# Moving operands stored as two parts, even and odd tokens, and read alternately, in a two-layer float32 encoder

### What does this kernel compute?

```python
for i in range(DEPTH):                      # DEPTH = 2
    hn = _rms(h, norm_mix[i])
    if i % 2 == 0:   # neighbourhood attention beside a bidirectional mLSTM
        h = h + _even_mixer(hn, ab_w_in[j], ..., ab_w_out[j])
    else:            # bidirectional gated linear attention
        h = h + _odd_mixer(hn, c_w_in[j], ..., c_w_out[j])
    h = h + _conv_ffn(_rms(h, norm_ffn[i]), ffn_w_up[i], ffn_conv_w[i], ffn_conv_b[i], ffn_w_down[i])
return h[:, N_META:]

def _conv_ffn(h, w_up, conv_w, conv_b, w_down):
    u = h @ w_up                            # 2048 -> 2 x 5632
    ...                                     # three taps along the tokens
    return (jax.nn.silu(g) * val) @ w_down  # 5632 -> 2048
```

### What does the change do?

The tiles that hold the split activations, `act_hi`, `act_lo` and `g_both`, get another axis: a row of 272 tokens is now the 136 even tokens and behind them the 136 odd ones. All that writes them (ScalarE and VectorE) reads its source with a step of two, through `parted`, and writes the two parts. TensorE reads each moving operand with the part as the innermost axis: token 0 from the even part, token 1 from the odd part, and so on, so products and their results keep the order of tokens. The down projections of the second layer lose `wide` and become three products of 256 columns, with one addition of VectorE for each group.

```diff
@@ add, the down projections
             add(f"down{layer}{part}", ffn_w_down[layer], full if nt == 16 else [4, 4, 3, 3], 4, "resid",
-                row0=f0, t0=down_t0, mid=True, wide=down_t0 == META)
+                row0=f0, t0=down_t0, mid=True)
@@ tiles
-        act_hi = sb("act_hi", [P, KT, T], F32R)
-        act_lo = sb("act_lo", [P, KT, T], F32R)
+        act_hi = sb("act_hi", [P, KT, 2, T // 2], F32R)
+        act_lo = sb("act_lo", [P, KT, 2, T // 2], F32R)
...
-        g_both = sb("g_both", [P, MT, 2, T], F32R, at=zone)
-        g_hi, g_lo = g_both[:, :, 0, :], g_both[:, :, 1, :]
+        g_both = sb("g_both", [P, MT, 2, 2, T // 2], F32R, at=zone)
+        g_hi, g_lo = g_both[:, :, 0, :, :], g_both[:, :, 1, :, :]
...
+        def parted(ap):
+
+            dims = [list(v) for v in ap.ap]
+            step, n = dims.pop()
+            return bass.AP(ap.tensor, ap.offset, dims + [[step, 2], [2 * step, n // 2]])
@@ ScalarE, the high part of normalised activations (and of the mixers' outputs alike)
-                A(act_hi[:, k, :], h[:, k, :], ACT.Copy, scale=vec[:, v0 + k:v0 + k + 1]).then_inc(S("x_hi"), 1)
+                A(act_hi[:, k, :, :], parted(h[:, k, :]), ACT.Copy, scale=vec[:, v0 + k:v0 + k + 1]).then_inc(S("x_hi"), 1)
@@ VectorE, evacuation
                     hh = h[:, bass.ds(i * (2 * g["ng"]) + 2 * grp, 2), t0:T]
-                    if g.get("wide"):
-                        link(V.tensor_tensor(hh, banks, hh, ALU.add))
-                        banks = ps[:, 2 * pair:2 * pair + 2, T - t0:2 * (T - t0)]
                     V.tensor_tensor(hh, banks, hh, ALU.add).then_inc(S("bank_free"), 1)
...
-                    high.append(chain.mark(V.tensor_copy(g_hi[:, bass.ds(i * 2 + m, 1), o0:T], gp[:, m:m + 1, o0:T])))
+                    high.append(chain.mark(V.tensor_copy(g_hi[:, bass.ds(i * 2 + m, 1), :, o0 // 2:], parted(gp[:, m:m + 1, o0:T]))))
...
-                    ins = V.tensor_tensor(g_lo[:, k, o0:T], gp[:, m:m + 1, o0:T], g_hi[:, k, o0:T].bitcast(F32), ALU.subtract)
+                    ins = V.tensor_tensor(g_lo[:, k, :, o0 // 2:], parted(gp[:, m:m + 1, o0:T]),
+                                          g_hi[:, k, :, o0 // 2:].bitcast(F32), ALU.subtract)
...
-                per = 7 if g["evac"] == "conv" else g["ng"] if g.get("wide") else 0
+                per = 7 if g["evac"] == "conv" else 0
@@ VectorE, the low part of normalised activations (and of the mixers' outputs alike)
-                V.scalar_tensor_tensor(act_lo[:, k, :], h[:, k, :], vec[:, v0 + k:v0 + k + 1], act_hi[:, k, :].bitcast(F32),
+                V.scalar_tensor_tensor(act_lo[:, k, :, :], parted(h[:, k, :]), vec[:, v0 + k:v0 + k + 1], act_hi[:, k, :, :].bitcast(F32),
                                        ALU.mult, ALU.subtract).then_inc(S("act_ready"), 1)
@@ TensorE
+                def moving(x_, kk):
+
+                    return x_[:, kk, :, t0 // 2:].rearrange("p a b -> p b a")
...
-                            o2 = ps[:, 2 * (grp % 2) + m, :].rearrange("p (a b) -> p a b", a=2)
...
-                                if g.get("wide"):
-                                    mm(o2, wh, g_both[:, kk, :, t0:T], start=(c == 0 and k == 0), stop=False)
-                                else:
-                                    mm(o, wh, xh[:, kk, t0:T], start=(c == 0 and k == 0), stop=False)
-                                    mm(o, wh, xl[:, kk, t0:T], start=False, stop=False)
-                                ins = mm(o, wl, xh[:, kk, t0:T], start=False, stop=end)
+                                mm(o, wh, moving(xh, kk), start=(c == 0 and k == 0), stop=False)
+                                mm(o, wh, moving(xl, kk), start=False, stop=False)
+                                ins = mm(o, wl, moving(xh, kk), start=False, stop=end)
```

More of the change, by code:

```diff
@@ L757, in even @@
                         act.wait_ge(S("na_stored"), hd + 1)
-                        A(act_hi[:, 8 + hd, :], ntmp[:, hd % 4, :], ACT.Copy).then_inc(S("x_hi"), 1)
+                        A(act_hi[:, 8 + hd, :, :], parted(ntmp[:, hd % 4, :]), ACT.Copy).then_inc(S("x_hi"), 1)
                     n = at_tick(t, NA0 + 1, 1, NA_UNITS)
@@ L770, in even @@
                         act.wait_ge(S("ml_made"), k + 1)
-                        A(act_hi[:, k, :], y_ml[:, k, :], ACT.Copy).then_inc(S("x_hi"), 1)
+                        A(act_hi[:, k, :, :], parted(y_ml[:, k, :]), ACT.Copy).then_inc(S("x_hi"), 1)
                     yield
@@ L871, in high @@
                 act.wait_ge(S("used"), 8 * (G["gl_out0"]["it0"] - 1) + 5 + k // 4)
-                A(act_hi[:, k, Q0:T], o_tile(k)[:, Q0:T], ACT.Copy).then_inc(S("x_hi"), 1)
+                A(act_hi[:, k, :, Q0 // 2:], parted(o_tile(k)[:, Q0:T]), ACT.Copy).then_inc(S("x_hi"), 1)
             decay = decays()
@@ L1155, in low @@
                 dve.wait_ge(S("x_hi"), 24 + hd + 1)
-                V.tensor_tensor(act_lo[:, 8 + hd, :], ntmp[:, hd % 4, :], act_hi[:, 8 + hd, :].bitcast(F32),
+                V.tensor_tensor(act_lo[:, 8 + hd, :, :], parted(ntmp[:, hd % 4, :]), act_hi[:, 8 + hd, :, :].bitcast(F32),
                                 ALU.subtract).then_inc(S("act_ready"), 1)
@@ L1210, in even @@
                         dve.wait_ge(S("x_hi"), KT + k + 1)
-                        V.tensor_tensor(act_lo[:, k, :], y_ml[:, k, :], act_hi[:, k, :].bitcast(F32),
+                        V.tensor_tensor(act_lo[:, k, :, :], parted(y_ml[:, k, :]), act_hi[:, k, :, :].bitcast(F32),
                                         ALU.subtract).then_inc(S("act_ready"), 1)
@@ L1317, in low_gla @@
                 dve.wait_ge(S("x_hi"), 64 + k + 1)
-                V.tensor_tensor(act_lo[:, k, Q0:T], o_tile(k)[:, Q0:T], act_hi[:, k, Q0:T].bitcast(F32),
+                V.tensor_tensor(act_lo[:, k, :, Q0 // 2:], parted(o_tile(k)[:, Q0:T]), act_hi[:, k, :, Q0 // 2:].bitcast(F32),
                                 ALU.subtract).then_inc(S("act_ready"), 1)
```

### Where does the old version spend its time?

One profiled execution on the slowest core, in us unless ns is written; L12 is line 12 of the kernel. 1 busy time (PEld: TensorE's weight loads), 2 busy tenths in 40 slices (PEclk: granted clock), 3 DMA queues, 4 the chain that ended last, 5 costly groups with the idle time before them and its releaser, 6 DMA issues.

```text
span 2568.4 us, 50438 instructions
## 1 busy us (share of the span) xinstructions
PE 2529.5 (98%) x19301; PEld 2432.8 (95%) x19301; DVE 1672.4 (65%) x2301; ACT 1198.2 (47%) x1540; POOL 152.8 (6%) x186
## 2 busy tenths in 40 slices
PE   8999999999999999999999899999999999999999
PEld 6998998999999999999999888999999899989998
DVE  5446796576655665566565777576767667666674
ACT  4344645454433444344358545444544444434443
POOL 0000011200000000000000456100000000000000
PEclk9999999999999999999999999999999999999999
DMA  6544455555555555555555333456565555565654
GB/s 179 173 138 124 125 149 127 168 164 171 178 179 168 174 171 176 167 188 170 173 164 150 109 92 99 125 180 194 167 196 180 189 181 175 186 192 176 194 182 154
DMA packets 430508, 420.25 MB, mean 164 GB/s; under 512 B 26066, under 2 KB 428284, under 8 KB 430364
## 3 DMA queue, kind: packets, MB, share of 16 engines
q1 hardware_dynamic: 416448, 415.29, 51.8%
q10 hardware_dynamic: 13932, 3.17, 1.1%
HBM read 416.31 MB, written 2.10 MB: 163 GB/s over the span
## 4 chain that ended last, share of the span: by engine, by line
PE 87%; DVE 6%; ACT 3%; issue 2%; ACTq 1%; POOL 1%; DMA 0%; DVEq 0%
PE ps L1408 27%; PE ps L1406 24%; PE ps L1407 24%; PE ps L1404 6%; DVE w_lo L916 2%; PE ps L1629 2%; ACT w_hi L536 1%; PE ps L1474 1%; PE ps L1473 1%; PE ps L1454 1%; DVE gl_e L1249 0%; DVE rt L1113 0%; DVE rt L1121 0%; PE ps L1475 0%; PE ps L1621 0%
## 5 line engine op out<-in xcount | busy, mean ns | idle before, releaser
L1406 PE MATMUL ps<-act_hi,w_hi 128*128 128x272 f32 (+1 forms) x4864 | 1410.7, 290 | 5.5 <-DVE w_lo L916 5.5
L1407 PE MATMUL ps<-act_lo,w_hi 128*128 128x272 f32 (+1 forms) x4864 | 1392.4, 286 | 0.0
L1408 PE MATMUL ps<-act_hi,w_lo 128*128 128x272 f32 (+1 forms) x4864 | 1391.2, 286 | 0.0
L916 DVE TENSOR_TENSOR w_lo<-raw,w_hi 128x1024 fp32r<-128x1024 f32 (+1 forms) x800 | 951.3, 1205 | 575.4 <-ACT w_hi L536 552.3
L536 ACT ACTIVATE w_hi<-raw 128x1024 fp32r<-128x1024 f32 (+1 forms) x797 | 819.5, 1038 | 787.2 <-PE ps L1408 765.7
L1406 PEld LDWEIGHTS ps<-act_hi,w_hi 128*128 128x128 f32 x4864 | 917.3, 189 | 13.3 <-issue 9.0
L1407 PEld LDWEIGHTS ps<-act_lo,w_hi 128*128 128x128 f32 x4864 | 918.3, 189 | 1.5
L1408 PEld LDWEIGHTS ps<-act_hi,w_lo 128*128 128x128 f32 x4864 | 917.9, 189 | 0.0
L1408 PE MATMUL ps<-g_both,w_lo 128*128 128x272 f32 (+1 forms) x1408 | 400.9, 285 | 0.0
L1408 PEld LDWEIGHTS ps<-g_both,w_lo 128*128 128x128 f32 x1408 | 265.2, 188 | 0.0
L1404 PE MATMUL ps<-g_both,w_hi 128*128 128x512 f32 x704 | 247.3, 395 | 0.0
(11 more groups left out here) (241 smaller groups left out, 1325.2 us busy)
## 6 DMA issues: line engine op xcount, KB each, us to landing
raw<-in_ffn_w_up SPq DMA_DIRECT2D x352, 512.0 KB, 4.6
raw<-in_ffn_w_down SPq DMA_DIRECT2D x128, 512.0 KB, 3.5
raw<-in_ab_w_in SPq DMA_DIRECT2D x96, 512.0 KB, 3.7
raw<-in_c_w_in SPq DMA_DIRECT2D x96, 512.0 KB, 3.7
raw<-in_ffn_w_down SPq DMA_DIRECT2D x64, 384.0 KB, 3.7
raw<-in_ab_w_out SPq DMA_DIRECT2D x32, 512.0 KB, 3.4
raw<-in_c_w_out SPq DMA_DIRECT2D x32, 512.0 KB, 4.3
tok<-in_x SPq DMA_DIRECT2D x4, 512.0 KB, 7.9
```

The source lines that it names most:

```text
L916: V.tensor_tensor(w_lo[:, s % 4, 0:kc * 256], raw[:, s % 4, 0:kc * 256], w_hi[:, s % 4, 0:kc * 256].bitcast(F32), ALU.subtract).then_inc(S ...
L1406: mm(o, wh, xh[:, kk, t0:T], start=(c == 0 and k == 0), stop=False)
L1407: mm(o, wh, xl[:, kk, t0:T], start=False, stop=False)
L1408: ins = mm(o, wl, xh[:, kk, t0:T], start=False, stop=end)
```

### How long did it take before?

| what | value |
|---|---|
| median of 3 executions | 2572.63 us |
| profiled execution, its own time | 2570.12 us |
| span of the profiled execution | 2568.4 us |
| TensorE products (PE) | 2529.5 us busy, 98%, x19301 |
| TensorE weight loads (PEld) | 2432.8 us busy, 95% |
| VectorE (DVE) | 1672.4 us busy, 65% |
| ScalarE (ACT) | 1198.2 us busy, 47% |
| granted TensorE clock, mean | 0.997 of full speed |
| HBM read | 416.31 MB, 163 GB/s over the span |
| projection products of 272 columns | 3 x 2816 (activations) + 3 x 704 (first layer's down) |
| projection products of 258 columns | 3 x 2048 |
| pairs of 512 and 256 columns | 704 (second layer's down) |

### What was expected?

The prediction took TensorE to bound the kernel, its products waiting partly for the moving operand. It summed -110 us of waits, +3 us for the three products and some capping to about 2,480 us, range 2,390 to 2,590.

### Did it help?

Faster: a run takes 5.3% less time than it did.

The kernel after takes 2433.59 us (2432.55 to 2436.14) against 2571.93 us for the kernel before on the same chip: a ratio of 0.9465, 95% interval 0.9448 to 0.9481. The profiled span fell from 2568.4 to 2430.9 us, by 137.5 us.

A forecast was written before the change was run, and what follows sets the result against it.

The forecast's parts named there:

- the products bound the kernel, and that part of their time was waiting for the operand: TensorE, busy 98% of the span: products fill 2,302 us against 2,082 at one tick per column; the rest is operand waits.
- about half of 220 us would go: All TensorE products: of the 220 us taken as waits for the moving operand, about half disappears, entered as -110 us.
- two parts in turn give each part twice the time between its reads: TensorE's moving operand reads: alternating between two parts doubles each part's time between reads, so about half of 220 us goes.
- a jump to the other part might cost a second tick per column, for a time near 4,430 us: Slower case, TensorE operand reads: 5.0 million columns take 4,165 us in place of 2,302; chance 0.2.
- three products of 256 columns in place of a pair of 512 and 256 cost 3 us: Second layer's down projections: 704 x (3 x 118 - 350) ns, 3 us more, less some VectorE additions.
- VectorE would cap the gain in the scan near 6%: Bidirectional scan stage: VectorE is already busy for 8.50 of 9 us, which limits the gain there to near 6%.
- the reads with a step of two lie off the path: Strided source reads by VectorE and ScalarE were taken to lie off the path; no time was entered for them.
- -110 and +3: Terms of the sum: 110 us of operand waits saved, 3 us added by three products in place of a pair.
- the capping: Term for VectorE's limit on the scan stage's gain, written "+ some capping" in the sum, without a figure.

### Why was the prediction right on the direction and short on the size?

**The main cause.** TensorE bounds the kernel, and what its products cost depends on the order in which the moving operand is read. Read straight through, a product of 272 columns cost 126 ns; read in turn from an even and an odd part, it costs 115.8 ns. With all else of the change in place and only that order undone, the products cost 126.1 ns again and the kernel took 2563.4 us, against 2571.5 before and 2433.6 after the change.

**That the products bound the kernel, and that part of their time was waiting for the operand: right.** Products started back to back at the full granted clock of 2.4 GHz (0.997 of it in the mean), every 125.6 ns for 272 columns, which is 1.1 ticks of that clock a column. All products together shrank from 2,307 to 2,145 us, and in the stages where TensorE is busy throughout the whole of it arrived: an up projection of the first layer went from 169.5 to 155.7 us.

**That about half of 220 us would go: the step that was mis-sized.** 220 us was the time above one tick per column, and 110 were to go; for the half no row was given. By the distances of every stage it was 225 us before and 63 after: 162 went, which is 72%. Of what is left, some 36 us are not a matter of columns at all: a product costs 111.7 ns with 208, 240, 256 or 258 columns, against 107 at one tick per column for 256 or 258. The other 26 us are 2.5 ns on each product of 272.

**That two parts in turn give each part twice the time between its reads: right in kind.** Take the columns in pairs, and let the first of a pair move on by a constant step from pair to pair. By one element a product of 272 columns takes 115.8 ns, by two (which the straight read does) 122 to 126, by three 183.0, by four 243.3. From three to four that is 60 ns more for one element of step. As an estimate from these two, 60 ns less than 183 gives 123 for two, close to what a straight read pays, and 63 for one, far below the 115.8 at which something else holds the product. By that estimate the straight read stood just on the wrong side of a limit, and the change moved it well to the other. The distance between the two places plays no part at a step of one: 1, 2, 4, 8, 16, 32, 64 and 136 elements all give 115.8 to 115.9 ns. Nor do the form of the operand (pairs of neighbours, written as two axes, 126.1 ns) or the number of different elements (half the row read twice, 125.8 ns). The rule is not exact, and it covers these orders alone: two neighbours from either part in turn took 175.0 ns and four places in turn 145.0, where the first of a pair jumps back and forth. No step above four was tried. What TensorE waits for inside a read stays open.

**That a jump to the other part might cost a second tick per column, for a time near 4,430 us: it did not.** The changed kernel jumps some 544 bytes at each column, and no order tried was faster at 272 columns. The Trainium skill (SBUF — State Buffer, in Door 1: The DMA port swizzle) says that SBUF has lines of 16 bytes, that an access which crosses to a new line pays a penalty, and that two hits in each line are enough for the full rate. Column by column this trace disagrees: the jumping order takes 115.8 ns, and every second element, two hits in each 16 bytes, takes 243.4. If the first and the second columns of the pairs are each taken as a stream of its own, the rule fits better, since a stream that steps by four elements meets a new line each time and takes twice as long, and one that steps by two has two hits a line. That the chip reads in two such streams was not shown, and two orders speak against it: in two neighbours from either part in turn, and in four places in turn, each stream changes its line at every pair, and they took 175.0 and 145.0 ns, not 243.

**That three products of 256 columns in place of a pair of 512 and 256 cost 3 us: right beside the straight read, and too low beside the new one.** Read straight, three take 3 x 117.8 ns against 350 for the pair, 2.4 us over 704. But the pair, too, gains from being read in turn: with the pair put back, and read in turn, it took 327.4 ns against 335 for three products, and the kernel 2429.9 us against 2433.6. So the second half of the change gives 4 to 5 us away.

**That VectorE would cap the gain in the scan near 6%: right that some stages cap it, wrong on which.** The forecast cited 9 us of the scan's `r` projection in which VectorE was busy for 8.50. Over that whole stage it was busy for 69.8 of 107.3 us, and the stage kept nearly all its gain (107.3 to 102.0 us, where its products alone shrank by 5.6). The cap lay where the mixers' small steps, chains over VectorE, ScalarE, GpSimd and TensorE, set the pace: the attention input projection gained 2.4 of its 11.7 us (194.2 to 191.8), the scan's `v` projection 2.1 of 7.7 (183.6 to 181.4). In all 25 of 162 us came back as waits.

**That the reads with a step of two lie off the path: it held.** They cost VectorE nothing and ScalarE some 30 ns each, and in the chain that ended last after the change ScalarE's writing of the high parts has 0%.

The forecast's -110 and +3 alone give 2,466 us; its 2,480 leaves some 14 us for the capping, which its sum writes with the wrong sign. Measured are -162, the three products included, and 25 given back, to 2433.6. The products gained 55 us more than forecast, and the larger loss to waits hid some 11 us of that.

### What carries over to other kernels?

Where float32r products stand back to back and cost more than about one tick per column, look at the distance of their starts, not at their durations, and try the order in which the moving operand is read: pairs of columns that move on by one element from pair to pair were the fastest here, whatever the distance within a pair, and reading every second element cost about twice the time. A wide product that was worth having under the old order should be measured again under the new one before it is dropped; here it was still worth 4 to 5 us. And a gain on the bounding engine arrives only where that engine is busy without a break: beside the mixers' chains of small steps most of it turned into waits here.

### What was not expected of the hardware?

- A product of 208, 240, 256 or 258 columns starts every 111.7 ns, read in turn: from 208 to 258 columns another cost than the columns holds it. Each product also loads its own weights (20005 loads for 20005 products), which makes that load a candidate; it was not tried.
- More places are not better: four in turn took 145.0 ns at 272 columns (two places 115.8, straight 126.1), two neighbours from either part in turn 175.0, more than both.
- Where a straight read of 258 columns begins matters by some 2 ns: 119.7, 117.8, 117.2 and 119.5 ns at 0, 16, 28 and 32 bytes into the row, and 118.9 to 119.4 at 56 bytes in the kernel before.
- The cost of the straight read showed no sign of how busy VectorE was: 118.8 ns for 258 columns in a stretch of the scan's stage with VectorE busy for 8.50 of 9 us, 118.9 in the scan's output projection with VectorE busy for 31.95 of 45.21 us.
